# Second layer's feed-forward: three of four modulation quarters move to later places in the weight stream

### What does this kernel compute?

```python
def first_block(x, c, ..., w_mod, b_mod, ..., w_mlp_in, w_mlp_out):   # x (1, 256, 1024), c (1, 1024)
    c_act = jax.nn.silu(c)
    for l in range(2):
        mod = c_act @ w_mod[l] + b_mod[l]                  # w_mod[l]: 1024 x 6144
        sh1, sc1, gt1, sh2, sc2, gt2 = jnp.split(mod, 6, axis=-1)
        ...
        h = rms_norm(x, g_norm_mlp[l]) * (1.0 + sc2[:, None]) + sh2[:, None]
        y = jnp.square(jax.nn.relu(h @ w_mlp_in[l])) @ w_mlp_out[l]   # 1024 -> 4096 -> 1024
        x = x + gt2[:, None] * y
    return x
```

### What does the change do?

The four quarters of section 5 of layer 1 stood behind `w+1`, `w+2`, `w+3` and `w+4`. They now stand behind `w+1`, `w+3`, `w+5` and `w+6`. The order of fetches, the order of VectorE's work and the places of TensorE's reductions all follow from this table; the amount of each stays as it was.

```diff
@@ def stream()
     for i, section in enumerate(((0, 5), (1, 0), (1, 1), (1, 2))):
         after[section] = [mlp[0] + 2 + (28 * (4 * i + q)) // 15 for q in range(4)]
-    after[1, 5] = [mlp[1] + 1 + q for q in range(4)]
+    after[1, 5] = [mlp[1] + i for i in (1, 3, 5, 6)]
     sections = [(l, s) for l in range(2) for s in range(6)]
```

### What does the profiler show before the change?

The page is one execution under the profiler, slowest core; times in us unless marked ns, Lnnn a source line. Parts: engine busy times, 40 slices in busy tenths (PEclk is TensorE's granted clock), DMA queues, the critical chain, the costliest instruction groups (busy, mean ns, idle before and its releaser), DMA issues.

```text
span 1786.4 us, 27050 instructions
## 1 busy us (share of the span) xinstructions
PE 1704.6 (95%) x10625; PEld 1467.5 (82%) x10625; DVE 1195.1 (67%) x1488; ACT 961.8 (54%) x1265; POOL 67.6 (4%) x61
## 2 busy tenths in 40 slices
PE   5989999999898999999999999999999999999997
PEld 3767899988577999888888999888887787887875
DVE  2684777767748555637575444637578888998886
ACT  2665544446654444536454434546456776767774
POOL 0050000000400000000000000000000000000000
PEclk7899999999899999999999999999999999999999
DMA  9565488845546555554254555454255999999994
GB/s 339 174 224 189 161 297 274 277 155 187 167 139 223 194 188 188 163 164 142 95 179 152 183 189 180 151 168 142 95 185 185 329 320 333 337 324 341 342 327 143
DMA packets 278899, 381.65 MB, mean 214 GB/s; under 512 B 8851, under 2 KB 217946, under 8 KB 278794
## 3 DMA queue, kind: packets, MB, share of 16 engines
q1 hardware_dynamic: 276576, 377.26, 64.0%
q0 software_dynamic: 416, 1.44, 0.3%
q10 hardware_dynamic: 1802, 1.50, 0.3%
HBM read 379.12 MB, written 1.05 MB: 213 GB/s over the span
## 4 chain that ended last, share of the span: by engine, by line
PE 82%; DVE 10%; ACT 4%; issue 2%; DMA 1%; POOL 0%; SPq 0%; DVEq 0%; ACTq 0%
PE bank L1909 69%; DVE w_low L1134 4%; ACT w_high L574 3%; PE bank L1957 2%; PE bank L2004 1%; PE bank L2018 1%; PE bank L2157 1%; DMA raw<-in_w_mod_dram 1%; PE bank L2190 1%; DVE turned L1186 1%; PE bank L2351 1%; DVE mod_sums L1215 1%; ACT probs L902 1%; DVE h_low L1174 1%; PE bank L2212 1%
## 5 line engine op out<-in xcount | busy, mean ns | idle before, releaser
L1134 DVE TENSOR_TENSOR w_low<-raw,w_high 128x2048 fp32r<-128x2048 f32 (+3 forms) x325 | 712.1, 2195 | 296.5 <-ACT w_high L574 294.7
L574 ACT ACTIVATE w_high<-raw 128x2048 fp32r<-128x2048 f32 (+3 forms) x325 | 595.9, 1836 | 223.1 <-PE bank L1909 217.8
L1909 PE MATMUL bank<-h_high,w_high 128*128 128x256 f32 x1248 | 358.7, 287 | 5.0 <-DVE h_low L1174 2.4
L1909 PE MATMUL bank<-h_low,w_high 128*128 128x256 f32 x1248 | 353.6, 283 | 0.0
L1909 PE MATMUL bank<-h_high,w_low 128*128 128x256 f32 x1248 | 353.4, 283 | 0.0
L1909 PE MATMUL bank<-w_high,h_high 128*128 128x512 f32 (+2 forms) x768 | 300.6, 391 | 12.7 <-DVE w_low L1134 11.4
L1909 PE MATMUL bank<-w_high,h_low 128*128 128x512 f32 (+2 forms) x768 | 292.9, 381 | 0.0
L1909 PE MATMUL bank<-w_low,h_high 128*128 128x512 f32 (+2 forms) x768 | 292.5, 381 | 0.0
L1909 PEld LDWEIGHTS bank<-h_high,w_high 128*128 128x128 f32 x1248 | 239.6, 192 | 13.7 <-issue 4.6
L1909 PEld LDWEIGHTS bank<-h_low,w_high 128*128 128x128 f32 x1248 | 239.8, 192 | 1.3
L1909 PEld LDWEIGHTS bank<-h_high,w_low 128*128 128x128 f32 x1248 | 239.7, 192 | 0.0
(11 more groups left out here) (291 smaller groups left out, 1799.0 us busy)
## 6 DMA issues: line engine op xcount, KB each, us to landing
raw<-in_w_gu_exp_dram SPq DMA_DIRECT2D x160, 512.0 KB, 5.5
raw<-in_w_in_dram SPq DMA_DIRECT2D x52, 1024.0 KB, 5.2
raw<-in_w_mod_dram SPq DMA_DIRECT2D x48, 1024.0 KB, 5.5
raw<-in_w_dn_exp_dram SPq DMA_DIRECT2D x40, 1024.0 KB, 6.6
raw<-in_w_mlp_in_dram SPq DMA_DIRECT2D x32, 1024.0 KB, 5.7
raw<-in_w_mlp_out_dram SPq DMA_DIRECT2D x32, 1024.0 KB, 4.9
raw<-in_w_gu_dense_dram SPq DMA_DIRECT2D x22, 1024.0 KB, 5.1
raw<-in_w_out_dram SPq DMA_DIRECT2D x16, 1024.0 KB, 5.0
```

The source lines that it names most:

```text
L574: return nc.scalar.activation(dst, src, ACT.Copy, scale=scale)
L1134: V.tensor_tensor(wlo[w % SPLIT][:, 0:n], raw[raw_of(w) % RAW][:, 0:n], whi[w % SPLIT][:, 0:n].bitcast(F32), ALU.subtract).then_inc(raw_us ...
L1909: ins = T.matmul(out, lhsT, rhs, start=start and i == 0, stop=stop and i == len(pairs) - 1)
```

### What were the times without the change?

| what | value |
|---|---|
| median of three runs | 1785.78 us (1784.88 to 1786.11) |
| the profiled execution's own time, and its span | 1788.26 us, 1786.4 us |
| TensorE (PE) busy over the span | 1704.6 us (95%) |
| VectorE (DVE), ScalarE (ACT) busy over the span | 1195.1 us (67%), 961.8 us (54%) |
| TensorE, VectorE busy from 541 to 560 us | 15.62 us, 17.33 us of 19.00 |
| TensorE, VectorE busy from 560 to 580 us | 18.35 us, 17.75 us of 20.00 |
| TensorE, VectorE busy from 580 to 600 us | 20.00 us, 8.94 us of 20.00 |
| TensorE, VectorE busy from 620 to 740 us | 119.52 us, 63.78 us of 120.00 |
| granted TensorE clock from 560 us to 740 us | 1.00 of full speed |

### What happened to the run time?

New time over old: 0.9984, so close to no change.

| what | before | after |
|---|---|---|
| median of 17 runs each, taken together | 1785.78 us (1784.32 to 1791.21) | 1782.68 us (1781.52 to 1786.79) |
| ratio of after to before | | 0.9984, 95% interval 0.9977 to 0.999 |
| the profiled execution's own time, and its span | 1788.26 us, 1786.4 us | 1782.1 us, 1780.3 us |
| TensorE busy over the span | 1704.6 us | 1705.1 us |

The change makes the kernel 0.16% faster, 2.9 us by the ratio (1.8 to 4.1 us by the interval); the medians differ by 3.1 us. A later comparison, with the changed kernel run again on one chip beside the kernel before, gave 0.9975 (0.9965 to 0.9986). A repeat of the kernel before gave 1.0002 (0.9993 to 1.001) there, so the method itself shows no difference where there is none.

A forecast was written before the change was run, and what follows sets the result against it. VectorE was taken to set the pace at the feed-forward's start, TensorE from about 580 us. Waits of 3.11 and 0.78 us plus 0.1 us at each gave 3.9 to 4.2 us saved: 1781.7 us, between 1780.2 and 1784.0.

The forecast's parts named there:

- both waits: Second layer's feed-forward: TensorE idles 3.11 us before block 0's down product, 0.78 us before block 1's; both vanish.
- The down product was forecast to start: Block 0 of the second layer's feed-forward: down product may start at 557.6, as the up product runs out at 557.77.
- the late quarters delay the third low activations: Third and fourth quarters delay block 2's low activations to about 579.5; TensorE asks near 581, 1.4 us to spare.
- the fetches keep their pace: Second layer's feed-forward: fetches are not slowed, each buffer still being freed some 15 us ahead of use.
- first wait: TensorE's 3.11 us ahead of block 0's down product, from the second quarter's four steps; claimed to go entirely.
- The sum of the stage: Second layer's feed-forward: 3.89 us of waits plus 0.1 us at each vanished wait, given as 3.9 to 4.2 us.
- 0.1 us for the start behind each: At each vanished wait of TensorE, a pipelined start gains 0.1 us more.
- TensorE carries the gain to the end: After the waits: the 3.9 to 4.2 us last to the end, the rest of the stage being bound by TensorE.
- The strongest way to slower: Third and fourth quarters put 6.2 us on TensorE at later blocks while 3.9 are saved: 1788.1 us; slower 0.04.

### Why was the prediction right, with two of its terms off?

The main cause of the measured gain is that VectorE, which works in program order, no longer sums a modulation quarter ahead of the activations that TensorE waits for. The part from the second feed-forward's second weight piece to the second block took 192.83 and 193.43 us in two profiles of the kernel before, and 188.43 us in both of the changed one: 4.4 and 5.0 us less. With the old order of fetches and only one of the four summing steps per quarter it took 188.02 us, and the whole kernel 0.9983 (0.9974 to 0.9992) of the time before, so it is VectorE's summing time in that place that cost, and not the order of the fetches. Of the gain, 1.8 to 3.4 us were lost again behind the router in the pairs of profiles, and the timed gain was 2.9 us (0.9984, 0.9977 to 0.999).

Point by point:

- That TensorE waits 3.11 and 0.78 us for low activations, the first because VectorE sums the second quarter ahead of them, and that both waits go: right. The changed kernel has no idle time of its matmuls there. The down product was forecast to start 4.42 us behind the start of VectorE's low part of piece w+2, the third weight piece of this feed-forward (557.6 less 553.18); it started 4.34 us behind it (552.48 less 548.14).
- That the late quarters delay the third low activations, yet with 1.4 us to spare: right. They started 573.87 us into the span, and an earlier one needed 0.74 us from its start to the product that used it (551.74 to 552.48 us); the product began at 575.94 us, which leaves 1.3 us.
- That the fetches keep their pace: right. In the changed kernel no engine waited for one between 543 and 620 us.
- That each quarter moved gives back its own wait, 3.1 and 0.8 us, was not claimed, and would have been wrong. With the second quarter alone moved, the wait came back one block later as 4.3 us and the kernel took 1.002 of the time before. With the fourth alone moved it took 1.0006 (0.9997 to 1.0015), with the first wait, 3.23 us, still there. What counts is how many quarters stand ahead of each low activation in VectorE's order.
- The sum of the stage, 3.9 to 4.2 us (the two waits, 3.89 us, and 0.1 us for the start behind each, which comes to 4.1): mis-sized, it measured 4.4 and 5.0 us. The next two points say by what.
- The first wait was taken at 3.11 us, as it was read in a profile in which TensorE came late to it. The granted clock had fallen there while the up product ahead of it ran (the clock is the third number from the end):

```profile
545.00:547.00 2.00, 1.73 (x7) 1.46 (x8) 2.00 (x7) 1.21 (x3) 0.00 (x0) 0.65 0.00 0
547.00:549.00 2.00, 2.00 (x10) 1.92 (x10) 1.81 (x4) 1.95 (x2) 0.00 (x0) 0.50 0.00 0
```

  TensorE ran out of work 9.78 us behind the start of the low part of piece w+1, the second weight piece (557.77 less 547.99). In the second profile it ran out 9.39 us behind it (552.21 less 542.82) and waited 3.50 us. The down product started 12.89 us behind that low part in both profiles of the kernel before and 9.53 and 9.52 us behind it in those of the changed one, so 3.4 us were to be had there and not 3.1. The 0.1 us of the start do not show: the first matmul of that product took 0.50 us before and after. With the second wait, 0.78 us, this gives 4.1 of the 4.4 us of the first pair; the other 0.3 us belong to no single wait and stay unexplained.
- A wait was priced at its length. In the second profile of the kernel before the wait of 3.50 us was followed by a granted clock of 0.50 (1.2 GHz), and the down product behind it took 7.38 us; at full clock one took 5.75 us. These 1.63 us and the 3.4 us make up the 5.0 us of the second pair; the wait of 0.78 us was gone there already, as TensorE came later to it. In the first profile the clock stayed at 1.00 behind the wait of 3.11 us. The Trainium skill, "TensorE: Matmul & The Clock Gate", section "What's actually happening", says that a gate halves the clock according to how busy the engine has been lately, and that how many matmuls a kernel runs at the low clock at its start varies from run to run. The traces here agree: behind a wait of over 3 us the clock fell in three of four profiles, and over the first 73 us of the kernel before it was 0.81 in one profile and 0.93 in the other.
- That TensorE carries the gain to the end: only in part. Between the stage and the router nothing was lost (605.85 and 605.80 us). From the router to the end the kernel before took 439.73 and 441.17 us and the changed one 443.12 and 443.01 us. Between 1330 and 1380 us, which holds the router, the granted clock was 1.00 and 0.93 in the profiles of the kernel before and 0.90 in both of the changed one. In all eight profiles of this study, edited kernels among them, the part took longer the lower that number was (439.73 us at 1.00, 441.17 and 441.20 us at 0.93, 442.70 to 443.12 us at 0.90). So the clock is where the time went; why it falls longer there in the changed kernel is not settled.
- The two errors have opposite signs: the stage gained more than forecast, and part of that was lost behind the router. It is in part luck that 1781.7 us came within 1.0 us of the measured 1782.68 us. A gain over 0.2% was held likelier than one below (0.66 to 0.30); the first comparison gave 0.16% (0.10 to 0.23%) and a later one 0.25% (0.14 to 0.35%), so on which side of 0.2% the gain lies is not settled.
- The strongest way to slower, the late quarters landing on TensorE, did not happen. The changed order with the sums cut to a quarter took 188.37 us in this part against 188.43 us with all of them.

### What carries over to other kernels?

When side work sits in the program order of an engine that feeds TensorE, count for each product how much of it stands ahead of its last operand, and move it until each block has slack; moving one piece behind the next deadline moves the wait, and here made the kernel slower. Price a wait of TensorE as its length and, as three of the four waits of over 3 us measured here showed, as a possible stretch at half clock in the product that follows; look also whether the engine came to the wait late in the profile that is read, as it did here by 0.39 us. Where a forecast gain is a few microseconds, compare kernels stage by stage between fixed points of the trace, because the clock elsewhere in a single execution moved the span by as much.

### What did the runs show of the hardware?

After idle times of TensorE of 3.23, 3.50 and 4.3 us the granted clock fell to 0.50 for about 3 to 7 us, and 24 matmuls took 7.41, 7.38 and 8.07 us instead of 5.75 us. In the kernel with the 4.3 us it fell while the engine still stood idle; in the two others the clock was still 1.00 in the stretch in which the engine started again (555 to 557 us) and 0.69 and 0.50 in the next. After an idle time of 3.11 us it stayed at 1.00. The clock also fell where no single wait was long: at the start of this feed-forward, where TensorE waits again and again for 0.2 to 0.5 us, it went to 0.50 in four of the eight profiles, those of the kernel before (first profile) and the changed kernel (second profile) among them. Apart from such stretches the program repeats very closely: the 606 us between the stage and the router differ by less than 0.1 us among eight profiles (605.79 to 605.88 us).
